# A decoder layer on 8 cores: the first three FFN1 panels accumulated chunk by chunk in six PSUM banks

**Trace summary.** The page is one execution under the profiler, slowest core; times in us unless marked ns, Lnnn a source line. Parts: engine busy times, 40 slices in busy tenths (PEclk is TensorE's granted clock), DMA queues, the critical chain, the costliest instruction groups (busy, mean ns, idle before and its releaser), DMA issues.

```text
span 422.4 us, 4345 instructions; the slowest of 8 cores (412.8 to 422.4 us)
## 1 busy us (share of the span) xinstructions
PE 359.2 (85%) x1556; PEld 278.9 (66%) x1556; DVE 323.4 (77%) x508; ACT 206.2 (49%) x328; POOL 6.6 (2%) x16
## 2 busy tenths in 40 slices
PE   3304879999997799999999897999969999999991
PEld 1303658888885678777877776783648887678860
DVE  2477855587985687779984996978698878789966
ACT  2004345434442454344442465348859767676740
POOL 0000000000000000000000010000000000010000
PEclk9999989999999699999999999999999999999997
DMA  6999997999999799999999997697799999987321
GB/s 154 356 272 255 364 311 280 305 291 319 302 304 346 254 318 323 350 334 358 286 323 364 309 304 251 248 307 242 225 331 337 360 329 322 348 258 278 111 88 50
DMA packets 16503, 121.10 MB, mean 287 GB/s; under 512 B 1697, under 2 KB 2721, under 8 KB 9058
## 3 DMA queue, kind: packets, MB, share of 16 engines
q1 hardware_dynamic: 15794, 118.33, 85.4%
q0 software_dynamic: 688, 2.49, 1.6%
HBM read 120.29 MB, written 0.52 MB: 286 GB/s over the span
## 4 chain that ended last, share of the span: by engine, by line
PE 48%; DMA 21%; issue 13%; SPq 7%; DVE 7%; ACT 3%; POOL 1%; POOLq 0%; DVEq 0%; ACTq 0%
DMA raw<-up 10%; DMA w_raw<-down 9%; PE ps L382 8%; PE ps L384 8%; PE ps L383 8%; SPq L312 6%; PE ps L421 5%; PE ps L423 5%; PE ps L422 5%; DMA w_pool<-w_pool 3%; PE ps L526 3%; DVE low L285 2%; DVE w_lo L834 1%; PE ps L408 1%; PE ps L534 1%
## 5 line engine op out<-in xcount | busy, mean ns | idle before, releaser
L382 PE MATMUL ps<-high,u_hi 128*128 128x512 f32 (+1 forms) x304 | 123.4, 406 | 20.5 <-DVE low L285 18.2
L285 DVE TENSOR_TENSOR low<-raw,high 128x1024 fp32r<-128x1024 f32 (+1 forms) x100 | 115.6, 1198 | 10.9 <-ACT high L623 10.8
L384 PE MATMUL ps<-high,u_lo 128*128 128x512 f32 (+1 forms) x304 | 118.6, 390 | 0.0
L383 PE MATMUL ps<-low,u_hi 128*128 128x512 f32 (+1 forms) x304 | 118.5, 390 | 0.0
L623 ACT ACTIVATE high<-raw 128x1024 fp32r<-128x1024 f32 (+1 forms) x100 | 98.1, 1033 | 11.8 <-DMA raw<-up 11.8
L856 DVE SCALAR_TENSOR_TENSOR piece<-piece,c_row 128x1024 f32<-128x1024 f32 x72 | 85.7, 1221 | 17.6 <-DMA piece<-ada 17.4
L382 PEld LDWEIGHTS ps<-high,u_hi 128*128 128x128 f32 x304 | 58.3, 192 | 34.7 <-DVE low L285 18.6
L630 ACT ACTIVATE w_hi<-w_raw 128x1024 fp32r<-128x1024 f32 x44 | 44.2, 1054 | 55.1 <-DMA w_raw<-down 55.1
L834 DVE TENSOR_TENSOR w_lo<-w_raw,w_hi 128x1024 fp32r<-128x1024 f32 x44 | 51.8, 1220 | 23.5 <-ACT w_hi L630 23.5
L384 PEld LDWEIGHTS ps<-high,u_lo 128*128 128x128 f32 x304 | 58.1, 191 | 12.6
L383 PEld LDWEIGHTS ps<-low,u_hi 128*128 128x128 f32 x304 | 58.3, 192 | 11.3 <-issue 0.5
(11 more groups left out here) (109 smaller groups left out, 211.5 us busy)
## 6 DMA issues: line engine op xcount, KB each, us to landing
raw<-up SPq DMA_DIRECT2D x20, 2048.0 KB, 15.5
piece<-ada SPq DMA_DIRECT2D x14, 2048.0 KB, 19.6
w_raw<-down SPq DMA_DIRECT2D x22, 1024.0 KB, 8.7
piece<-ada SPq DMA_DIRECT2D x16, 512.0 KB, 17.5
raw<-up SPq DMA_DIRECT2D x8, 512.0 KB, 21.7
raw<-w_in SPq DMA_DIRECT2D x2, 2048.0 KB, 18.9
raw<-w_out SPq DMA_DIRECT2D x2, 2048.0 KB, 13.0
h<-x_rows SPq DMA_DIRECT2D x2, 512.0 KB, 10.6
```

The lines of the kernel that those rows point to most:

```text
L285: eng.tensor_tensor(low[s][:, k, 0:n], raw[s][:, k, 0:n], high[w % HIGH][:, k, 0:n].bitcast(f32), ALU.subtract).then_inc(low_ok, 1)
L382: pe.matmul(out, x_h, high[hs][:, k, 0:n], start=(k == 0), stop=False)
L383: pe.matmul(out, x_h, low[ls][:, k, 0:n], start=False, stop=False)
L384: mm = pe.matmul(out, x_l, high[hs][:, k, 0:n], start=False, stop=(k == last))
```

**Old kernel.**

| stretch, us | PE busy us | DVE busy us | granted PE clock | DMA share | GB/s |
|---|---|---|---|---|---|
| 0 to 15 | 3.75 | 5.08 | 1.00 | 0.78 | 223 |
| 15 to 30 | 3.65 | 8.49 | 1.00 | 0.99 | 288 |
| 30 to 40 | 2.60 | 8.81 | 1.00 | 1.01 | 272 |
| 40 to 50 | 8.21 | 7.22 | 1.00 | 1.01 | 331 |
| 50 to 60 | 7.06 | 6.90 | 0.83 | 1.01 | 333 |
| 60 to 70 | 10.00 | 3.42 | 1.00 | 0.89 | 320 |
| 70 to 80 | 10.00 | 6.57 | 1.00 | 0.86 | 262 |
| 80 to 100 | 20.00 | 14.85 | 1.00 | 0.96 | 301 |
| 100 to 120 | 20.00 | 17.24 | 1.00 | 0.96 | 309 |
| 120 to 140 | 14.96 | 12.48 | 0.95 | 1.00 | 335 |
| 140 to 160 | 20.00 | 16.65 | 0.88 | 0.84 | 280 |
| 160 to 180 | 19.32 | 15.00 | 1.00 | 1.01 | 340 |
| 180 to 200 | 19.56 | 16.71 | 1.00 | 0.99 | 346 |
| 200 to 225 | 24.41 | 23.45 | 1.00 | 0.98 | 314 |
| 225 to 260 | 30.92 | 28.02 | 1.00 | 0.96 | 318 |
| 260 to 300 | 38.58 | 31.61 | 1.00 | 0.68 | 235 |
| 300 to 400 | 93.84 | 85.45 | 1.00 | 0.89 | 301 |

**Reference program.**

```python
c_act = silu(c)                                   # c: (1, 1024)
mods = c_act @ w_ada + b_ada                      # 9 * 1024: shift, scale, gate of three sub-layers
sh1, sc1, gt1, sh2, sc2, gt2, sh3, sc3, gt3 = split(mods, 9)

u = h * (1 + sc1) + sh1                           # h = x: (1024, 1024)
f = (silu(u @ w1) * (u @ w3)) @ w2                # FFN1, width 2816
h = layer_norm(alpha * h + 0.5 * (1 + gt1) * f)

u = h * (1 + sc2) + sh2
z = u @ w_in + b_in                               # q, k, v, pool
y = concat(window_attention(z), pool_mixer(z)) @ w_out + b_out
h = layer_norm(alpha * h + (1 + gt2) * y)

u = h * (1 + sc3) + sh3
f = (silu(u @ w1b) * (u @ w3b)) @ w2b             # FFN2, same shapes as FFN1
h = layer_norm(alpha * h + 0.5 * (1 + gt3) * f)
```

**Change tried.** The early ada rows and the first three up panels are streamed in eight stages, one for each chunk of k: two ada rows per partition (scale and shift of that chunk, 1 MB) and that chunk of panels 0, 1 and 2 (768 KB, rows of 2 KB). A stage's chunk of `u` is multiplied with its chunk of all three panels for both tiles, in six PSUM banks, which are finished together after the eighth stage. The steps of these three blocks (silu, gate, transposes, down) then follow one another, and from panel 3 on the order is as before. The transposes of x use two PSUM banks in four rounds; ScalarE writes `u_hi`, which VectorE did. The late ada pieces move: the sums of block 2 go, block 3 has six, and two pieces (13 and 14) instead of one are summed around the last block. No load is split in quarters any more.

```diff
-BUSY = range(1, BLOCKS - 2)
+FIRST = 3
+STAGES = KC
+BUSY = range(FIRST, BLOCKS - 2)
...
-ADA_AHEAD = {2: (4,), 3: (5,), 4: (6, 7), 5: (8,), 6: (9, 10), 7: (11,), 8: (12, 13)}
-SUMS_IN = {2: 4, 3: 6, 4: 6, 5: 6, 6: 6, 7: 6, 8: 6}
-ADA_LAST, ADA_MIX, ADA_END = 14, (15, 16), 17
+ADA_AHEAD = {3: (4,), 4: (5, 6), 5: (7,), 6: (8, 9), 7: (10,), 8: (11, 12)}
+SUMS_IN = {3: 6, 4: 6, 5: 6, 6: 6, 7: 6, 8: 6}
+ADA_LAST, ADA_MIX, ADA_END = (13, 14), (15, 16), 17
...
-    order = [("ada", 0), ("ada", 1), ("ada", 2), ("w", 0), ("ada", 3), ("w", 1), ("w2", 0), ("w", 2), ("w2", 1)]
-    for b in BUSY:
+    order = [("w2", 1), ("w", FIRST), ("w2", 2)]
+    for b in range(FIRST - 1, BLOCKS - 2):
...
+            def stage_ada(k):
+
+                if k >= RAW:
+                    sp.wait_ge(ada_sum, 2 * (k - RAW) + 2)
+                groups = slice(k % 2, GROUPS, 2)
+                sp.dma_start(s_ada[k % RAW][:, :, :], t["ada"][k // 2][:, groups]).then_inc(raw_in[k % RAW], 16)
+
+            def stage_panels(k):
+
+                if k >= RAW:
+                    sp.wait_ge(stage_done, k - RAW + 1)
+                sp.dma_start(s_raw[k % RAW][:, :, :], t["up"][0, 0:FIRST, :, k].rearrange("b p n -> p b n")).then_inc(s_w_in[k % RAW], 16)
...
+            for k in range(STAGES):
+                if k + 1 < STAGES:
+                    stage_ada(k + 1)
+                else:
+                    load_w2(0)
+                stage_panels(k)
...
+            def stage(k, e):
+
+                s, j, p, tile = k % RAW, k % (2 * HIGH), e // 2, e % 2
+                x_h, x_l = u_hi[:, tile, k], u_lo[:, tile, k]
+                pe.matmul(ps[:, e], x_h, s_high[j][:, p], start=(k == 0), stop=False)
+                pe.matmul(ps[:, e], x_h, s_low[s][:, p], start=False, stop=False)
+                return pe.matmul(ps[:, e], x_l, s_high[j][:, p], start=False, stop=(k == STAGES - 1))
...
+            for k in range(STAGES - 1):
+                pe.wait_ge(u_ready, k + 1)
+                pe.wait_ge(s_low_ok, k + 1)
+                for e in range(2 * FIRST):
+                    mm = stage(k, e)
+                mm.then_inc(stage_done, 1)
+                if k in (1, 3):
+                    x_transposes(2 + k // 2)
...
+            for e in range(2 * FIRST - 2):
+                down(e)
+                if e + 2 < 2 * FIRST - 1:
+                    gated_transposes(e + 2)
+            for e in range(2 * FIRST, E2):
                 up(e, 0, 4)
                 gated_transposes(e - 1)
...
+            def stage_high(k):
+
+                act.wait_ge(s_w_in[k % RAW], 16 * (k // RAW + 1))
+                above(act, stage_done, k - 2 * HIGH + 1)
+                act.activation(s_high[k % (2 * HIGH)][:, :, :], s_raw[k % RAW][:, :, :], ACT.Copy).then_inc(s_high_ok, 1)
...
+            stage_sums(0)
+            stage_sums(1)
+            for k in range(STAGES):
+                first_low(k)
+                if k == STAGES - 1:
+                    w2_low(0, 0, 2)
+                stage_low(k)
+                if k + 2 < STAGES:
+                    stage_sums(k + 2)
...
-            ada(ADA_LAST, 0, 2)
+            ada(ADA_LAST[0], 0, 3)
...
             gated_low(e + 1)
-            ada(ADA_LAST, 2, 4)
+            ada(ADA_LAST[0], 3, 4)
+            ada(ADA_LAST[1], 0, 4)
             gate_product(e + 2)
```

More of the change, by code:

```diff
@@ L76, in sums_in @@
     return [(EARLY + n // GROUPS, n % GROUPS) for n in range(before, through)], range(EARLY + before // GROUPS, EARLY + through // GROUPS)
-DIAGONALS_IN = 4
-SPREAD_AT = {11: (0, 0), 12: (0, 1)}
+DIAGONALS_IN = 6
+SPREAD_AT = {15: (0, 0), 16: (0, 1)}
 def stream():
-    order = [("ada", 0), ("ada", 1), ("ada", 2), ("w", 0), ("ada", 3), ("w", 1), ("w2", 0), ("w", 2), ("w2", 1)]
-    for b in BUSY:
+    order = [("w2", 1), ("w", FIRST), ("w2", 2)]
+    for b in range(FIRST - 1, BLOCKS - 2):
         ahead = [("ada", a) for a in ADA_AHEAD.get(b + 1, ())]
         order += ahead[:1] + [("w2", b + 1), ("w", b + 2)] + ahead[1:]
-    order += [("ada", ADA_LAST), ("w", ZA), ("w2", BLOCKS - 1), ("w", ZB), ("w", ZC)] + [("ada", a) for a in ADA_MIX]
+    order += [("ada", a) for a in ADA_LAST]
+    order += [("w", ZA), ("w2", BLOCKS - 1), ("w", ZB), ("w", ZC)] + [("ada", a) for a in ADA_MIX]
     order += [("wo", 0), ("wo", 1)] + [("w", w) for w in range(G0, G0 + 3)] + [("w2", BLOCKS), ("w2", BLOCKS + 1)]
@@ L103 @@
 ORDER = stream()
-STREAM = [what for what in ORDER if what[0] != "w2"]
+STREAM = [("stage", k) for k in range(STAGES)] + [what for what in ORDER if what[0] != "w2"]
 PLACE = {what: n for n, what in enumerate(STREAM)}
-QUARTERED = 6
 V_BADA, V_G1, V_B1, V_G2, V_B2, V_BOUT, V_PS = 0, 72, 80, 88, 96, 104, 112
@@ L143, in layer @@
     low = [at(f"low{s}", [P, KC, H], f32r, raw_at + s * KC * H * 4) for s in range(RAW)]
+    high_at = cur[0]
     high = [at(f"high{s}", [P, KC, H], f32r) for s in range(HIGH)]
+    s_ada = [at(f"s_ada{s}", [P, 2, D], f32, raw_at + s * KC * H * 4) for s in range(RAW)]
+    s_raw = [at(f"s_raw{s}", [P, FIRST, H], f32, raw_at + s * KC * H * 4 + 2 * D * 4) for s in range(RAW)]
+    s_low = [at(f"s_low{s}", [P, FIRST, H], f32r, raw_at + s * KC * H * 4 + 2 * D * 4) for s in range(RAW)]
+    s_high = [at(f"s_high{j}", [P, FIRST, H], f32r, high_at + j * 4 * H * 4) for j in range(2 * HIGH)]
     mixed = at("mixed", [P, KC, P], f32, cur[0])
@@ L167, in layer @@
     coef = at("coef", [P, 3, 2, KC], f32)
+    base1 = at("base1", [P, 2, KC], f32)
     keep = at("keep", [P, 2, 2, KC], f32)
@@ L204, in sem @@
             return ctx.enter_context(nc.semaphore(name))
-        raw_in = [[sem(f"raw_in{s}_{q}") for q in range(GROUPS)] for s in range(RAW)]
+        raw_in = [sem(f"raw_in{s}") for s in range(RAW)]
+        s_w_in = [sem(f"s_w_in{s}") for s in range(RAW)]
         w2_in = [sem(f"w2_in{s}") for s in range(2)]
@@ L210, in layer @@
         high_ok, low_ok = sem("high_ok"), sem("low_ok")
+        base_ok, s_high_ok, s_low_ok, stage_done = sem("base_ok"), sem("s_high_ok"), sem("s_low_ok"), sem("stage_done")
         w2h_ok, w2l_ok = sem("w2h_ok"), sem("w2l_ok")
@@ L245, in step, with bank @@
             return 1, e - E2, OWN, G0 + e - E2
+        def bank(e):
+            return ps[:, e if e < 2 * FIRST else UP + e % 2]
         def panel_used(w):
+            if w == FIRST - HIGH:
+                return stage_done, 2 * HIGH + 2
             if w < BLOCKS:
@@ L266, in used, with landed, high_of, parts_ready @@
             kind, x = STREAM[n]
+            if kind == "stage":
+                return (stage_done, x + 1) if x < STAGES - 1 else (up_done, 2 * FIRST)
             return {"w": panel_used(x), "wo": (part_done, PARTS_BEFORE[2] + 1 + 2 * x), "ada": (ada_sum, GROUPS * (x + 1))}[kind]
[L269 to L274, removed]
+        def landed(eng, n):
+            eng.wait_ge(raw_in[n % RAW], 16 * (n // RAW + 1))
+        def high_of(w):
+            return high[(w + 1) % HIGH]
+        def parts_ready(w, q):
+            return 4 * (w - FIRST) + q + 1
         def width(w):
@@ L282, in low_part @@
             for q in range(q0, q1):
-                eng.wait_ge(high_ok, 4 * w + q + 1)
+                eng.wait_ge(high_ok, parts_ready(w, q))
                 k, n = slice(2 * q, 2 * q + 2), width(w)
-                eng.tensor_tensor(low[s][:, k, 0:n], raw[s][:, k, 0:n], high[w % HIGH][:, k, 0:n].bitcast(f32),
+                eng.tensor_tensor(low[s][:, k, 0:n], raw[s][:, k, 0:n], high_of(w)[:, k, 0:n].bitcast(f32),
                                   ALU.subtract).then_inc(low_ok, 1)
@@ L307, in load @@
                     src = t["up"][1, x - G0]
[L308 to L314, removed]
+                sp.dma_start(dst[:, :, :], src).then_inc(raw_in[n % RAW], 16)
             def load_w2(v):
@@ L322, in load_w2 @@
                 sp.dma_start(w2_raw[v % 2][:, :, :], t["down"][v // BLOCKS, v % BLOCKS]).then_inc(w2_in[v % 2], 16)
-            sp.dma_start(c_one, t["c"]).then_inc(c_in, 16)
+            def stage_ada(k):
[7 more added lines that the diff above has]
+                sp.dma_start(s_raw[k % RAW][:, :, :], t["up"][0, 0:FIRST, :, k].rearrange("b p n -> p b n")).then_inc(s_w_in[k % RAW], 16)
+            sp.dma_start(c_one, t["c"]).then_inc(c_in, 16)
+            stage_ada(0)
+            sp.dma_start(vec[:, :], t["vec"]).then_inc(vec_in, 16)
+            sp.dma_start(tables[:, :], t["tables"]).then_inc(tables_in, 16)
+            for tile in range(2):
+                sp.dma_start(h[tile][:, :], t["x_rows"][tile]).then_inc(x_in, 16)
+            for k in range(STAGES):
[4 more added lines that the diff above has]
+                stage_panels(k)
             for kind, x in ORDER:
@@ L327, in _ @@
                     load_w2(x)
[L328 to L334, removed]
+                else:
+                    load(PLACE[kind, x])
             for half, cols in enumerate(halves):
@@ L372, in panel_product @@
```

(146 more changed lines are left out.)

4 lines of the change are left out of this document (2 added, 2 removed).

**Estimate beforehand.** Transfers were taken to set the pace, FFN1 ending when its bytes have come. 427 - 6 (pauses) + 1 (2 KB rows) + 2 (ada sums) = 424 us, then 423 us for a possible middle-stage gain; range 413 to 431 us.

**After the run.** The kernel now needs 6.3% more time.

The changed kernel takes 454.09 us (median of 4 runs, 453.88 to 454.90); the kernel before, with one more run beside it, 425.75 us. The ratio is 1.063, with a 95% interval of 1.056 to 1.071: 28 us slower. The profiled execution has a span of 453.1 us on its slowest core, core 3; the shortest core has 437.6 us. The experiments further down ran on a chip that grants TensorE a lower clock under load (means of 0.83 to 0.92 per core, for 0.93 to 0.97 of the changed kernel here), and the kernel before takes 444 to 445 us there, so they are compared only with each other and with the kernel before on that chip.

The account below looks back on a forecast made before the run.

Parts of the forecast that it names:

- strongest counter-case: Early stages: 2 KB rows move at 220 instead of 290 GB/s, costing 7 us, all sums on the path: 432 us.
- FFN1 ends when its bytes have come: End of FFN1: set by some 70 MB of transfers up to its last down panel; the change removes no byte.
- The rows of 2 KB, priced at 1 us: Early stages: three panels come in 2 KB rows instead of 4 KB and 16 KB ones, estimated cost 1 us.
- the last chunk, expected at about 62 us: Early stages: TensorE still waits for the last chunk, at about 62 us.
- The transfers' pauses of 8 us, of which 6 us were to come back: FFN1, 60 to 225 us: transfer gaps, partly waits for buffers a late TensorE has not freed; some 6 us return.
- Three more ada sums before the next gate product, charged at half of 3.7 us: VectorE, between last down panel and next gate product: three more sums of 1.22 us each, half charged.
- 22 us of TensorE work done earlier: After the early rows: three panels instead of one are done, about 96 products of 0.23 us, 22 us.

**Why the prediction was wrong: the stages read scattered rows, and the transfers paused behind them.**

**The outcome.** The prediction was 423 us, in a range of 413 to 431 us that ended below its own strongest counter-case of 432; the kernel takes 454.09 us, 1.063 of the kernel before.

**The main cause.** FFN1 still ends when its bytes have come, and they came 23.6 us late, for two reasons. The first is the eight stages. They fetch, for each of the 128 partitions, two ada rows of 4 KB out of every 16 KB and one 2 KB chunk out of every 16 KB of three panels. Read so, the transfers move 244 GB/s at 20 to 55 us (mean of the eight cores, DMA engines 0.96 busy on the slowest), where the kernel before moved 314 GB/s in that stretch. The last chunk is split at 72 to 80 us, and the sums of the first three panels cannot be closed earlier. The second is a pause of the transfers behind the stages, with a DMA share of 0.27 at 80 to 100 us. By the windows of the two slowest cores 3.2 MB are missing at 75 us and 7.1 MB at 100 us; at 320 GB/s, the rate of the windows around, I estimate 10 us for the first and 12 us for the second. What hangs behind the end of FFN1 adds 3.2 us for ada sums and 3.9 us for a transfer, which makes the 30.7 us by which the two profiled spans differ; the medians differ by 28.3 us.

What the runs show of this. On a second chip, which grants TensorE a lower clock (0.83 to 0.92 per core for 0.93 to 0.97 on the first) and where the change cost 15 us (459.87 us for 445.00 us), laying the stages' bytes side by side in memory brought the rate to 339 GB/s, the last chunk to 56 to 58 us and the time to 448.00 us in one series and 444.71 us in another. With compact memory but packets as short and as many as in the change it was 442.88 us, with the kernel before at 444.28 us. By the slowest of all cores that is the whole loss; on cores 0 to 3 alone, which have the higher clock there, it is 11 to 12 of 18 us. So it is shown that scattered rows make the stages slow and that this is the larger part of the loss on that chip. On the first chip, that of the result, the layout was not changed; there the spans of the cores follow their last chunk (437.6 us with it split at 71.6 us, 442.1 and 443.0 us at 74.2 and 74.9 us, 448.6 to 453.1 us at 75.8 to 80.1 us), though the pause is shorter on the first of these cores as well. That the pause costs 12 us there is an account by bytes, which no run has tested.

**The rows of 2 KB, priced at 1 us, and the last chunk, expected at about 62 us.** This is the step that failed. No row stood behind the 1 us. It was meant for the length of the rows; it was the place of the rows in memory that slowed them, by bytes 10 us on the slowest core, and the last chunk was split at 72 to 80 us. The counter-case of the prediction, 2 KB rows at 220 GB/s, had the direction and nearly the rate, but not the ada rows: it charged the panels alone, 7 us. With the ada rows alone laid side by side the kernel took 451.16 us for 459.87 us on the second chip (on cores 0 to 3 alone 448.0 for 451.6 us).

**The transfers' pauses of 8 us, of which 6 us were to come back.** This term failed as well, in its sign: a larger pause was made. Six PSUM banks close together, so the first down steps come late; the stream's head, down panel 2, waits 28.4 us for a buffer until the first down panel has been used, and the DMA share is 0.27 at 80 to 100 us, 14.6 us of idle engines. Whether that alone costs time depends on who sets the pace afterwards. On the second chip, with a granted clock of 0.81 to 0.91 in long stretches, putting the loads with free slots first filled the pause (on one core 0.94 for 0.38) and gave 1.9 us of 459.87, no more than the scatter: TensorE, 100% busy, made the transfers wait at 120 to 140 us instead. With the rows side by side the same order gave about 3 us on cores 0 to 3. On the first chip the transfers run at a share of 0.99 to 1.01 from 100 to 180 us, so there the pause probably costs more, up to the 12 us by bytes; the order alone was not run there.

**FFN1 ends when its bytes have come.** This held. The last down panel landed at 253.23 us for 229.64. It was the reason to forecast a small gain, and it is also why the loss came through undiminished: the bytes that were late in the stages and the pause were late at the end of FFN1.

**Three more ada sums before the next gate product, charged at half of 3.7 us.** They stand on the chain nearly in full: behind the last down panel's low part VectorE runs from 257.02 to 262.74 us through the five sums before the gate product. From the panel's landing to the issue of the pooling weights it is 24.2 us for 21.1, so 3.2 us instead of 1.9. Behind them the transfer of the pooling weights takes 16.03 us for 12.16, 3.9 us more, a term that the sum did not have; on the other cores where the kernel before has this transfer on its chain it took 12.9 to 14.4 us, so part of it can be the choice of core.

**22 us of TensorE work done earlier.** With compact memory and short packets the work is indeed done early: at 20 to 55 us TensorE is 27.85 us busy on one core, for 20.98 us in the change on the same core and chip. But even then the time is that of the kernel before (442.88 for 444.28 us), so the head start is not turned into time. What takes it back was not isolated; the pause at 60 to 80 us (a share of 0.53), the ada sums and TensorE at a granted clock of 0.79 to 0.90 in the stretches that follow are candidates.

**What to carry to other kernels.**

When a load is cut along another axis, price it by what lies between its rows in memory, not by the row's length alone: 2 KB and 4 KB packets ran at 325 GB/s from compact memory and at 240 GB/s out of a layout made for the old order, so a layout follows the order of reading. Watch what a stage that closes everything at once does to the buffers behind it, and do not let one load that waits for a buffer stand at the head of a stream of loads that could go. And before a stall is repaired, see who sets the pace after it: filling a pause of the transfers brought 1.9 of 459.87 us where TensorE was full behind it.

**What the runs showed of the hardware that was not expected.**

- Busy DMA engines need not move bytes at their rate: at shares of 0.96 and 1.00 the stretch of 20 to 55 us moved 238 GB/s (scattered rows) and 340 GB/s (rows laid side by side). The Trainium skill, "DMA: Bandwidth & Descriptors", section "Latency and other measured facts", tells of copies that drop from 214 GB/s to 164 and to 103, about three quarters and half, when the rows of the partitions lie at a large power of two apart, and calls the mechanism an inference. The pitches there begin at 512 KiB; here it is 16 KB, the loss is about a quarter of the rate, and no run here shows the mechanism either.
- The kernel before also reads mostly 4 KB out of every 16 KB in these 35 us, and moves 314 GB/s (mean of eight cores). So a pitch of 16 KB alone is not enough; that two rows 8 KB apart and 2 KB chunks between them are slower was seen, why it is so stays open. Nor is the loss the same on all cores: with the same scattered rows single cores of one run on the second chip moved 235 to 305 GB/s.
- Packet length mattered little: 325 GB/s with 2 KB and 4 KB packets, 340 with 6 KB and 8 KB, in the same window of the same core. The Trainium skill, "DMA: Bandwidth & Descriptors", section "Specifications", gives 512 B as the least transfer for line rate; the runs here, with no loss beyond that 4% at 2 KB and 4 KB, do not speak against it and show nothing below 2 KB.
- The same kernel took 425.75 us in one place and 444 to 445 us in the other (two chips, by all that the times show), and the change costs 28 us in the first and 15 us in the second. The mean granted clock of the changed kernel's cores was 0.94 to 0.95 in the first and 0.86 to 0.90 in the second.
